# Norm outputs built in four operations per chunk instead of three, and another order of their products

### What is the reference?

```python
# second block
h = _rmsnorm(x, g_ffn[l]) * (1.0 + sc_f) + sh_f
x = x + gt_f * _peer(h, w_peer_q[l], peer_sub_keys[l], peer_u[l], peer_v[l])   # starts with h @ w_q
...
# third block
h = rmsnorm_3(x, g_mix[l]) * (1.0 + sc1) + sh1
proj = h @ w_in[l]
...
x = x + gt1 * (mixed @ w_out[l])
h = rmsnorm_3(x, g_ffn[l]) * (1.0 + sc2) + sh2
up = causal_dwconv(h @ w_up[l], ffn_conv_w[l], ffn_conv_b[l])
...
def rmsnorm_3(x, g):
    xf = x.astype(jnp.float32)
    y = xf * lax.rsqrt(jnp.mean(xf * xf, axis=-1, keepdims=True) + RMS_EPS)
    return (y * g.astype(jnp.float32)).astype(x.dtype)
```

### What does the change do?

VectorE's `scaled_parts` now multiplies by the reciprocal root alone, without the gain. ScalarE's `shifted_parts` applies gain and shift, twice for each chunk: once to `hT` in fp32, once to `h_high`. VectorE's low part is `hT - h_high` instead of a fused add and subtract. For a fresh input TensorE multiplies each chunk by high and low parts in turn, waiting for the low part of each, and takes the weights' low part last. The splits of the second (and, at "f2" and "f3", the first) weight piece move to between the last square and the root. VectorE's split of the second piece moves ahead of the scaling.

```diff
@@ -712,25 +712,20 @@
                 chunks = range(per * e, per * e + per)
                 if fresh:
                     for c in chunks:
-                        pe.wait_ge(*at(f"high:{fresh}:{c}"))
+                        pe.wait_ge(*at(f"parts:{fresh}:{c}"))
                         product(e, w_high, high, c, q)
-                    pe.wait_ge(split[s].low, q + 1)
-                    for c in chunks:
-                        product(e, w_low, high, c, q)
-                    for c in chunks:
-                        pe.wait_ge(*at(f"parts:{fresh}:{c}"))
-                        mm = product(e, w_high, low, c, q)
+                        product(e, w_high, low, c, q)
                 else:
                     for x in (high,) if late else (high, low):
                         for c in chunks:
                             product(e, w_high, x, c, q)
-                    pe.wait_ge(split[s].low, q + 1)
+                pe.wait_ge(split[s].low, q + 1)
+                for c in chunks:
+                    mm = product(e, w_low, high, c, q)
+                if late:
+                    pe.wait_ge(*at(late))
                     for c in chunks:
-                        mm = product(e, w_low, high, c, q)
-                    if late:
-                        pe.wait_ge(*at(late))
-                        for c in chunks:
-                            mm = product(e, w_high, low, c, q)
+                        mm = product(e, w_high, low, c, q)
                 mm.then_inc(*(last if e else (split[s].first, 1)))
 
             def parts_of(s, k, high, low, product, last, fresh=None, per=4, late=None):
@@ -1575,22 +1570,14 @@
                 ve.wait_ge(*at(f"{ready}:{c}"))
                 tt(V, low[:, c, :], whole[:, c, :], high[:, c, :].bitcast(F32), ALU.subtract, f"parts:{tag}:{c}")
 
-            def scaled_parts(tag, V, m, src, sq, gain, shift, gains):
-
-
-                ve.wait_ge(*at(gains))
+            def scaled_parts(tag, V, m, src, sq):
+
                 ve.wait_ge(*at(f"rs:{tag}"))
                 for c in range(DC + 2):
                     if c < DC:
-                        scale = m["rs"]
-                        ve.scalar_tensor_tensor(sq[:, c, :], src[:, c, :], gain[:, c:c + 1], scale, ALU.mult, ALU.mult) \
-                          .then_inc(*V.up(f"scaled:{tag}:{c}"))
+                        tt(V, sq[:, c, :], src[:, c, :], m["rs"], ALU.mult, f"scaled:{tag}:{c}")
                     if c >= 2:
-                        k = c - 2
-                        ve.wait_ge(*at(f"high:{tag}:{k}"))
-                        ve.scalar_tensor_tensor(h_low[:, k, :], sq[:, k, :], shift[:, k:k + 1],
-                                                h_high[:, k, :].bitcast(F32), ALU.add, ALU.subtract) \
-                          .then_inc(*V.up(f"parts:{tag}:{k}"))
+                        low_parts(tag, V, hT, h_high, h_low, c - 2, f"high:{tag}")
 
             def gained(tag, V, m, src, dst, gain, chunks=DC, at0=0, out=None):
                 ve.wait_ge(*at(f"rs:{tag}"))
@@ -2190,8 +2177,8 @@
             def peer():
                 m, V = A[2], sig[2, "ffn", "vector"]
                 lows(24, 2)
-                scaled_parts("f2", V, m, xT[:, :, :], m["sq"], amps[2][:, 1, :], mod_cols(2, 3), "gains:mod2")
                 lows(25, 2)
+                scaled_parts("f2", V, m, xT[:, :, :], m["sq"])
                 for k in range(26, 32):
                     lows(k, 2)
                 v8, i8, iota = m["v16"], m["i16"], m["v"]["iota"]
@@ -2403,8 +2390,8 @@
             def mix3():
                 m, V = A[3], sig[3, "mix", "vector"]
                 lows(0)
-                scaled_parts("x3", V, m, xT[:, :, :], m["sq"], amps[3][:, 0, :], mod_cols(3, 0), "gains:mod3")
                 lows(1)
+                scaled_parts("x3", V, m, xT[:, :, :], m["sq"])
                 for k in range(2, 6):
                     lows(k)
                 ve.wait_ge(tables_in[3], 16)
@@ -2439,8 +2426,8 @@
             def ffn3():
                 m, V = A[3], sig[3, "ffn", "vector"]
                 lows(16)
-                scaled_parts("f3", V, m, xT[:, :, :], m["sq"], amps[3][:, 1, :], mod_cols(3, 3), "gains:mod3")
                 lows(17)
+                scaled_parts("f3", V, m, xT[:, :, :], m["sq"])
                 def act_low(n):
                     ve.wait_ge(*at(f"act_high:{n}"))
                     tt(V, m["act_low"][:, n, :], m["act"][:, n, :], m["act_high"][:, n, :].bitcast(F32), ALU.subtract,
@@ -2512,11 +2499,8 @@
                 sc.wait_ge(*at(last))
                 act(A_, mod_rows[:, k, :], psum[:, 7, at0:at0 + 256], ACT.Copy, f"row:{tag}", *names)
 
-            def squares(tag, A_, src, sq, chunks, ready, k=None, s=3):
-
+            def squares(tag, A_, src, sq, chunks, ready):
                 for i in range(chunks // 2):
-                    if k is not None and i == chunks // 2 - 1:
-                        highs(k, s)
                     if ready:
                         sc.wait_ge(*at(ready(i)))
                     act(A_, sq[:, 2 * i:2 * i + 2, :], src[:, 2 * i:2 * i + 2, :], ACT.Square, f"sq:{tag}:{i}")
@@ -2547,11 +2531,14 @@
                 for q in (2 * k, 2 * k + 1):
                     high_half(q, s)
 
-            def shifted_parts(tag, A_, sq, shift):
-
+            def shifted_parts(tag, A_, sq, gain, shift, gains):
+
+                sc.wait_ge(*at(gains))
                 for c in range(DC):
                     sc.wait_ge(*at(f"scaled:{tag}:{c}"))
-                    act(A_, h_high[:, c, :], sq[:, c, :], ACT.Identity, f"high:{tag}:{c}", bias=shift[:, c:c + 1])
+                    for dst, name in ((hT, "h"), (h_high, "high")):
+                        act(A_, dst[:, c, :], sq[:, c, :], ACT.Identity, f"{name}:{tag}:{c}",
+                            scale=gain[:, c:c + 1], bias=shift[:, c:c + 1])
 
             def mixed_highs(m, A_, at0):
                 for c in range(at0, at0 + 4):
@@ -2825,10 +2812,11 @@
                 m, A_ = A[2], sig[2, "ffn", "scalar"]
                 highs(22, 2)
                 highs(23, 2)
-                squares("f2", A_, xT, m["sq"], DC, "x_mixed2:{}".format, 24, 2)
+                squares("f2", A_, xT, m["sq"], DC, "x_mixed2:{}".format)
+                highs(24, 2)
+                highs(25, 2)
                 root("f2", A_, m)
-                shifted_parts("f2", A_, m["sq"], mod_cols(2, 3))
-                highs(25, 2)
+                shifted_parts("f2", A_, m["sq"], amps[2][:, 1, :], mod_cols(2, 3), "gains:mod2")
                 for i in range(8):
                     if i < 6:
                         highs(26 + i, 2)
@@ -2915,9 +2903,9 @@
                 m, A_ = A[3], sig[3, "mix", "scalar"]
                 squares("x3", A_, xT, m["sq"], DC, lambda i: f"h:o2:{2 * i + 1}")
                 highs(0)
+                highs(1)
                 root("x3", A_, m)
-                shifted_parts("x3", A_, m["sq"], mod_cols(3, 0))
-                highs(1)
+                shifted_parts("x3", A_, m["sq"], amps[3][:, 0, :], mod_cols(3, 0), "gains:mod3")
                 for i in range(4):
                     highs(i + 2)
                     evict(A_, "qk3", i, m["qk"][:, 2 * i:2 * i + 2, :], ACT.Copy, None, *(["qk3_sb"] if i == 3 else []))
@@ -2943,10 +2931,11 @@
                 m, A_ = A[3], sig[3, "ffn", "scalar"]
                 highs(14)
                 highs(15)
-                squares("f3", A_, xT, m["sq"], DC, "x_mixed3:{}".format, 16)
+                squares("f3", A_, xT, m["sq"], DC, "x_mixed3:{}".format)
+                highs(16)
+                highs(17)
                 root("f3", A_, m)
-                shifted_parts("f3", A_, m["sq"], mod_cols(3, 3))
-                highs(17)
+                shifted_parts("f3", A_, m["sq"], amps[3][:, 1, :], mod_cols(3, 3), "gains:mod3")
                 fw, fb = m["v"]["f_w"], m["v"]["f_b"]
 
                 def silu(i):
```

### Where does the old version spend its time?

How to read it: one execution, slowest core, us unless ns; L and a number is a source line. 1 busy time by engine, 2 the same in 40 slices (tenths; PEclk the granted TensorE clock), 3 DMA queues, 4 the chain that set the end, 5 groups by cost and what they waited for, 6 DMA issues and landing times.

```text
span 2925.8 us, 57488 instructions
## 1 busy us (share of the span) xinstructions
PE 2764.1 (94%) x22544; PEld 2279.4 (78%) x22544; DVE 1414.5 (48%) x2953; ACT 1199.0 (41%) x2102; POOL 73.5 (3%) x140
## 2 busy tenths in 40 slices
PE   7899999999999999998898999999999999988997
PEld 5679865555555555555777999999999999977997
DVE  2545522121212122223255548886657777655783
ACT  3344422222222222222244454467764444455773
POOL 0000000000000000000000000000000000000000
PEclk9999989999999999999999999999999999999999
DMA  6675789999999999997474446655556666633452
GB/s 245 248 291 206 266 327 422 422 422 422 422 422 422 422 422 422 422 422 317 158 288 188 171 163 231 216 181 179 170 177 232 228 230 227 209 116 116 159 188 101
DMA packets 114938, 796.64 MB, mean 272 GB/s; under 512 B 13680, under 2 KB 13680, under 8 KB 22128
## 3 DMA queue, kind: packets, MB, share of 16 engines
q1 hardware_dynamic: 103536, 753.97, 66.5%
q0 software_dynamic: 11264, 40.71, 4.0%
HBM read 776.54 MB, written 18.09 MB: 272 GB/s over the span
## 4 chain that ended last, share of the span: by engine, by line
PE 89%; DVE 4%; ACT 3%; DMA 2%; issue 1%; POOL 0%; DVEq 0%; ACTq 0%; SPq 0%; POOLq 0%
PE psum L1006 16%; PE psum L765 15%; PE psum L1352 13%; PE psum L1323 11%; PE psum L1035 8%; PE psum L964 4%; PE psum L974 2%; PE psum L1437 2%; PE psum L649 2%; DMA weight_ring<-in_stream 2%; PE psum L1342 2%; PE psum L985 2%; PE psum L781 1%; PE psum L687 1%; PE psum L678 1%
## 5 line engine op out<-in xcount | busy, mean ns | idle before, releaser
L1873 DVE TENSOR_TENSOR work<-psum,work 128x256 f32<-128x256 f32 x132 | 56.1, 425 | 718.9 <-PE psum L985 718.9
L1571 DVE TENSOR_TENSOR ring_parts<-weight_ring,peer_parts 128x1024 fp32r<-128x1024 f32 x218 | 262.8, 1223 | 272.7 <-ACT peer_parts L2544 228.2
L2544 ACT ACTIVATE peer_parts<-weight_ring 128x1024 fp32r<-128x1024 f32 x218 | 225.9, 1055 | 295.4 <-PE psum L765 142.3
L1352 PE MATMUL psum<-h_low,v_high 128*128 128x256 f32 x2048 | 267.7, 284 | 4.1 <-ACT v_high L2884 4.1
L1352 PEld LDWEIGHTS psum<-h_low,v_high 128*128 128x128 f32 x2048 | 255.9, 192 | 4.3 <-issue 4.3
L1006 PE MATMUL psum<-weight_ring,work 128*64 128x256 f32 x2112 | 243.3, 383 | 0.8 <-ACT work L2677 0.8
L1035 PE MATMUL psum<-work 128*64 128x512 f32 x1056 | 233.9, 595 | 0.0
L1006 PEld LDWEIGHTS psum<-weight_ring,work 128*64 128x64 f32 x2112 | 149.7, 138 | 92.9 <-issue 26.9
L2884 ACT ACTIVATE v_high<-weight_ring 128x1024 fp32r<-128x1024 f32 x128 | 135.4, 1058 | 193.1 <-PE psum L1352 193.1
L2202 DVE TENSOR_TENSOR ring_parts<-weight_ring,peer_parts 128x1024 fp32r<-128x1024 f32 x128 | 156.8, 1225 | 101.6 <-ACT peer_parts L2840 101.3
L2358 DVE TENSOR_TENSOR ring_parts<-weight_ring,v_high 128x1024 fp32r<-128x1024 f32 x128 | 156.8, 1225 | 101.5 <-ACT v_high L2884 101.5
(11 more groups left out here) (309 smaller groups left out, 4716.2 us busy)
## 6 DMA issues: line engine op xcount, KB each, us to landing
weight_ring<-in_stream SPq DMA_DIRECT2D x455, 1024.0 KB, 5.4
work<-in_stream SPq DMA_DIRECT2D x198, 1024.0 KB, 14.4
chunkbuf<-in_stream SPq DMA_DIRECT2D x66, 1024.0 KB, 14.6
peer_scores<-chunkbuf POOLq DMA_DIRECT2D x61, 256.0 KB, 5.4
chunkbuf<-peer_scores POOLq DMA_DIRECT2D x61, 256.0 KB, 2.9
work<-in_rows POOLq DMA_DIRECT2D x1, 1312.0 KB, 16.9
xT<-in_x POOLq DMA_DIRECT2D x1, 1024.0 KB, 10.4
work<-in_ctx POOLq DMA_DIRECT2D x1, 1024.0 KB, 18.8
```

Source lines behind the costliest of these rows:

```text
L1352: mm = pe.matmul(acc[:, c, :], v[:, c * P:(c + 1) * P], wt, start=(first and k == 0 and c % 2 == 0), stop=False, skip_group_check=True)
L1571: ve.tensor_tensor(split[s].at(ring_parts, q), split[s].at(ring, q), high_halves[:, q % HIGHS, :].bitcast(F32), ALU.subtract).then_inc(spl ...
L2544: sc.activation(high_halves[:, q % HIGHS, :], split[s].at(ring, q), ACT.Copy).then_inc(split[s].high, 1)
```

### How long did it take before?

| | before |
|---|---|
| time, median of three runs | 2927.45 us (2926.28 to 2927.53) |
| profiled execution, its own time | 2927.53 us |
| its span in the trace | 2925.8 us |
| TensorE matmul busy (PE) | 2764.1 us, 94% |
| VectorE busy (DVE) | 1414.5 us, 48% |
| ScalarE busy (ACT) | 1199.0 us, 41% |
| chain of waits that ended last | PE 89%, DVE 4%, ACT 3%, DMA 2% |
| norm "f2", first piece of peer_q | 1684 to 1699.5 us of the span |
| norm "x3", first piece of qk3 | 2567 to 2584.5 us |
| norm "f3", first piece of up | 2707 to 2721.5 us |

### Did it help?

The kernel now needs 0.55% more time.

The changed kernel takes 2943.33 us (2942.86 to 2944.25) against 2927.04 us: 16.3 us slower, ratio 1.0055, 95% interval 1.0042 to 1.0067. The prediction was 2937.5 us in a range of 2934 to 2942: the direction was right, the time lies above the range. All 13 executions of the changed kernel on record lie between 2938.55 and 2948.31 us, with a median of 2942.86. The two traces differ by 2940.0 - 2925.8 = 14.2 us in span.

What follows compares the result with a forecast made beforehand. Handoffs among TensorE, ScalarE and VectorE set the end wherever the change acts. Delays of 2.9 (peer_q), 2.2 (qk3) and 4.0 (up), 9.1 in sum, with out2 and out3 make about 10 us: 2937.5 us, range 2934 to 2942.

Steps and rivals of the forecast that it cites:

- The main cause: At the norms, splits between last square and root: logarithm 3.3 us late before peer_q and up, 1.9 added before qk3.
- the supply of chunks: Before peer_q: activation pitch 0.4 us, chunk 0.8; chunk 7's low part there about 7.6 after the scaling starts.
- A second term: Before peer_q: 1.2 us of products after chunk 7's low part, first piece ending at 1701.9.
- The first chunk's handoff: At the norms: the first high part comes 0.4 us later, as ScalarE makes two activations per chunk.
- the loosest term: TensorE's granted clock after the longer idle times; slowed matmuls add up to 1 us to the first piece before peer_q.
- The order of products: At out2, eight products with the weights' low parts move behind TensorE's idle time: about 1 us; at out3, 0 to 0.4.

### Why the prediction had the direction right and the size too small

The forecast was 2937.5 us, 10 us more than before, at most 2942. The change cost 16.3 us (2943.33 us). The terms below are read between the same TensorE events of the traces, where the changed kernel is 14.86 us longer from the merge in the second block to the last mean square, 12.70 of it at the three norms.

**The main cause** of the 16.3 us was named rightly: the splits of weight pieces that the change puts between the last square and the reciprocal root. On the chain from a mean square to the next projection every microsecond of ScalarE counts, because TensorE has nothing else to do. The forecast was a logarithm 3.3 us later at two norms and 1.9 at the third; the trace shows 3.18, 1.89 and 3.18. With these splits alone moved, the kernel before became 0.25% slower (2934.76 against 2928.64 us; at the norms 9.5 us by the trace); with the splits put back in the changed kernel, it took 2934.51 instead of 2943.33 us, and 8.14 of the 12.70 us that it loses at the norms by the traces went.

**The step that failed is the supply of chunks.** The prediction took 0.40 us as the pitch of an activation from rows whose activation had a shift alone, so that two of them would cost no more per chunk than VectorE's two operations. The new activation has gain and shift as operands of 128 values each. It took 588 ns instead of 505, at a pitch of 0.49 us, so a chunk cost 0.98 us and not 0.8. Sixteen of them put the last low part 8.96 us behind the start of the scaling; the forecast was 7.6. With this arithmetic alone the kernel before became 5.4 us slower by the medians. The Trainium skill, in "ScalarE: Activation LUTs", section "What ACT_TABLE_LOAD costs", says that each such per-partition operand adds about 93 ns. The runs here agree: taking the gain out shortened the activation from 589 to 496 ns. The kernel before showed the price too. In its earlier stages it has 24 activations with gain and shift on the same shape, with a median of 585 ns (the three numbers are min, median and max), and behind norm "f3" two with scale and bias in one go took 1.09 us, a pitch of 0.50:

```profile
L2508 ACT ACTIVATE hT<-work,mod,amp x24: 583/585/600, 40.1 to 1396.8; 128x256 f32<-128x256 f32 x24
```

```profile
2723.31 1.09 ACT L2508 ACTIVATE work<-work,vec 128x256 f32<-128x256 f32 x2
```

**A second term was mis-sized with it.** Behind the last low part the forecast had 1.2 us of products up to the second piece; it took 1.59, 1.59 and 1.85 us, and 1.59 even with TensorE kept busy at 2.4 GHz. Together: (8.96 - 7.6) + (1.59 - 1.2) = 1.75 us at the first norm, less 0.2 us from a logarithm and a scaling a little early, so the second piece starts at 1703.5 on the time axis of the trace before, where 1701.9 was forecast. Over the three norms the delay was 3.97 + 3.42 + 5.31 = 12.7 us, not 9.1. These 3.6 us are the largest part of what the forecast of 10 us misses in the 14.86 us between the traces; the next is 0.94 us in the stage of the values, below.

**The first chunk's handoff** was forecast 0.4 us late. It became 1.04: TensorE now waits for the low part of the first chunk even for the product with its high part. From scaling to first product 2.21 us went, 1.17 before. This sits inside the numbers above, since the last chunk, and not the first, sets the end of the piece.

**TensorE's clock** was called the loosest term. In the changed kernel it adds almost nothing to the supply: at f2 and x3 the first piece ends 1.76 and 1.75 us behind the last low part, and 1.75 is what remained with the gain back and TensorE kept busy at 2.4 GHz. At up it cost 0.3 us. But it took away most of what a faster supply would have given. With the gain put back on VectorE the last low part came some 1.4 us earlier at each norm, and the pieces ended only 1.2 us earlier in sum; keeping TensorE busy freed another 3.3 us. So the gain back is worth 1.2 us at the norms at the clock as granted, and the gain back together with busy work is worth 4.5. The changed kernel with the busy work alone was not run; by the 0.3 us above it would give about that, an estimate. All this is by the traces; the intervals of the medians (2940.98, 2939.39 and 2943.33 us) overlap.

**The order of products** was forecast at about 1 us at out2 and 0 to 0.4 at out3. The changed kernel shows 0.39 + 0.50 = 0.9 and 0.68 - 0.25 = 0.4, the 0.68 being TensorE's longer wait for out3's first low part. Alone, the order cost nothing at norms f2 and f3 (-0.26 and +0.30 us). It cost 2.18 at x3, half of it behind a slow mean square.

**Not forecast: 0.94 us in the stage of the values**, which no line of the change touches. TensorE idles 4.11 us ahead of it in both traces and comes back at half clock, but stays there longer in the changed one. The windows of 4 us behind the restart, before and then changed, tell it by the granted clock, 0.57 and 1.00 against 0.50 and 0.86 (columns: window, length, busy us and count of each engine, granted clock, DMA share, GB/s):

```profile
2188.00:2192.00 4.00, 3.94 (x20) 3.97 (x21) 2.67 (x5) 0.42 (x1) 0.00 (x0) 0.57 0.77 293
2192.00:2196.00 4.00, 4.00 (x35) 4.00 (x34) 2.11 (x3) 1.72 (x3) 0.00 (x0) 1.00 0.00 0
```

```profile
2192.00:2196.00 4.00, 3.81 (x18) 3.84 (x19) 2.79 (x5) 0.52 (x2) 0.00 (x0) 0.50 0.81 301
2196.00:2200.00 4.00, 4.00 (x31) 4.00 (x31) 1.34 (x2) 1.36 (x2) 0.00 (x0) 0.86 0.00 0
```

Of the six traces of the experiments, some have this microsecond and some don't (+1.17 and +0.96 with the gain or the splits back, -0.13 to +0.08 with one part alone or with TensorE kept busy), so it goes with the granted clock and not with work that the change adds. What makes the clock stay low longer was not isolated. The Trainium skill, "TensorE: Matmul & The Clock Gate", section "Part 1: The HAM clock gate", says that the slow start varies between runs of one kernel. No kernel was traced twice here; what these traces show is that kernels with the same code in this stage differ by this microsecond.

**What stays open.** The parts don't add up by the traces: splits, order and arithmetic cost 10.04, 4.25 and 6.51 us one by one, 20.8 in sum, and together 14.86. Of the difference of 5.9 us, 4.2 are at the norm ahead of qk3, where order alone (+2.18) and arithmetic alone (+2.75) each met a slower mean square, worth 1.15 and 0.96 us, that the full change hides behind its splits. By the medians the parts do about add up: 6.1, 4.3 and 5.4 us, 15.8 in sum, against 16.3, each known to within some 3 to 4 us. So the shares of order and arithmetic are less certain than that of the splits, which was measured from both sides. The rest, what sets the granted clock behind a wait, and the 1.4 us between the 14.86 us of the traces and the 16.3 us of the medians were not isolated.

### What carries over to other kernels?

Between a reduction and the projection that waits for it, keep everything off the engine that makes the root. Here 3.88 us of splits came to stand there and delayed the root by 3.18 us; where that engine waited for its input anyway, a split cost nothing. Price an activation by its operands: at 128x256, one more per-partition operand is 93 ns, and sixteen in a row on the chain are 1.5 us. And before you shorten such a chain further, look at the granted clock of the matmuls behind it: where TensorE comes back at 1.2 GHz, a faster supply gives little until TensorE is kept busy.

### What did the runs show of the hardware?

- A table load of ScalarE took 1.28 us, and the activation behind it began 0.01 us later (load at 1689.64, logarithm at 1690.93). In the changed kernel the pair of loads for logarithm and exponential is on this chain at each of the three norms; before, the first of the pair was hidden behind the mean square at "f2" (load from 1685.59 to 1686.87, mean square until 1687.45).
- Matmuls of a constant by itself, 28 of 128 columns in a wait of 7.5 us, kept the granted clock at 1.00 and took the end of the first piece from 2.24 ("f2") and 3.10 ("f3") to 1.75 us behind its last input.
- The mean square of sixteen matmul records at x3 took 5.07 to 6.55 us in different traces of nearly the same code; the granted clock around it was 0.72 for the shortest and 0.57 for the longest. With one whole piece split behind the squares the longer one delayed the root by 1 us; with two pieces split it was hidden.
